# Feed-forward before its loop: VectorE's first turn written out, low parts of two token sums between its additions, two PSUM banks cleared by ScalarE

**Profiler page.** How to read it: one execution, slowest core, us unless ns; L and a number is a source line. 1 busy time by engine, 2 the same in 40 slices (tenths; PEclk the granted TensorE clock), 3 DMA queues, 4 the chain that set the end, 5 groups by cost and what they waited for, 6 DMA issues and landing times. The chain is left out here.

```text
span 3597.1 us, 86421 instructions
## 1 busy us (share of the span) xinstructions
PE 3376.4 (94%) x32938; PEld 2918.3 (81%) x32938; DVE 1733.8 (48%) x3396; ACT 1349.4 (38%) x2898; POOL 1686.0 (47%) x1512
## 2 busy tenths in 40 slices
PE   8999878888886999999999999999989999999999
PEld 8999767777775988888888887777768888888887
DVE  6113456666663284444444533333343744444444
ACT  5212444445542132333333434444453323333335
POOL 5434355555552544554545543344343445545455
PEclk9999999999997999999999999999999999999999
DMA  4422201111102311111111244444442111111111
GB/s 152 153 90 83 72 24 38 38 38 43 47 23 76 107 38 47 44 44 47 45 47 44 79 98 91 108 103 90 97 116 65 37 47 44 44 47 45 47 44 72
DMA packets 433025, 234.96 MB, mean 65 GB/s; under 512 B 191011, under 2 KB 417075, under 8 KB 431846
## 3 DMA queue, kind: packets, MB, share of 16 engines
q1 hardware_dynamic: 429170, 216.58, 21.5%
q10 hardware_dynamic: 3572, 14.33, 1.0%
HBM read 188.28 MB, written 47.80 MB: 66 GB/s over the span
## 5 line engine op out<-in xcount | busy, mean ns | idle before, releaser
L2528 DVE TENSOR_TENSOR H<-ps,H 128x512 f32<-128x512 f32 x608 | 419.5, 690 | 477.1 <-PE ps L2197 476.6
L2085 POOL TENSOR_TENSOR split<-work,split 128x512 fp32r<-128x512 f32 x280 | 382.9, 1373 | 504.2 <-ACT split L2356 497.0
L2197 PE MATMUL ps<-split,split 128*128 128x512 f32 x1824 | 516.6, 392 | 7.6 <-DVE H L2528 7.6
L2250 PE MATMUL ps<-xs,split 128*128 128x512 f32 x1920 | 513.7, 393 | 0.0
L1238 PE MATMUL ps<-arena 64*64 64x64 f32 (+2 forms) x8800 | 425.6, 236 | 50.2 <-DVE arena L1664 15.5
L2250 PEld LDWEIGHTS ps<-xs,split 128*128 128x128 f32 x1920 | 350.7, 189 | 68.5
L2197 PEld LDWEIGHTS ps<-split,split 128*128 128x128 f32 x1824 | 341.4, 189 | 79.2 <-DVE H L2528 8.5
L1238 PEld LDWEIGHTS ps<-arena 64*64 64x64 f32 x8800 | 320.1, 136 | 86.4 <-issue 34.3
L2250 PE MATMUL ps<-split,split 128*128 128x512 f32 x1440 | 367.2, 391 | 0.5 <-issue 0.5
L3111 PE MATMUL ps<-xs,split 128*128 128x384 f32 x1656 | 359.8, 353 | 2.6 <-POOL split L3025 2.6
L604 PE MATMUL ps<-mixed,wsplit_mix 128*128 128x384 f32 x1872 | 336.6, 342 | 11.5 <-DVE mixed L823 11.2
(11 more groups left out here) (319 smaller groups left out, 5865.6 us busy)
## 6 DMA issues: line engine op xcount, KB each, us to landing
work<-in_ffn_w_gu SPq DMA_DIRECT2D x168, 256.0 KB, 2.9
work<-in_ffn_w_down SPq DMA_DIRECT2D x168, 128.0 KB, 2.4
work<-in_cache_v SPq DMA_DIRECT2D x64, 256.0 KB, 3.8
work<-in_cache_k SPq DMA_DIRECT2D x256, 64.0 KB, 2.2
rkv_scratch<-lora ACTq DMA_DIRECT2D x24, 576.0 KB, 2.8
stage_mix<-in_rwkv_w_rkv SPq DMA_DIRECT2D x24, 512.0 KB, 3.7
work<-in_attn_w_qkv SPq DMA_DIRECT2D x24, 512.0 KB, 4.1
h_scratch<-H SPq DMA_DIRECT2D x2, 4608.0 KB, 12.5
```

What stands on the lines that cost most here:

```text
L2085: pool.tensor_tensor(w[1], frm, w[0].bitcast(F32), ALU.subtract).then_inc(u_lo, 1)
L2197: last = pe.matmul(full(DOWN + j % 2), w[part][:, (m % 2) * P:(m % 2 + 1) * P], mem.hid[xpart][:, SEG[h]], start=(a == 0), stop=(a == 2))
L2250: last = pe.matmul(full(to), unit(i)[part][:, k * P:(k + 1) * P], operand[xpart][:, k, :], start=(first and k == 0 and a == 0), stop=(k == ...
L2528: dve.tensor_tensor(at, full(DOWN + j % 2), at, ALU.add).then_inc(added, 1)
```

**Old kernel.**

| what | before |
|---|---|
| time, median of 3 | 3599.16 us (3599.12 to 3599.6) |
| the profiled execution's own time | 3598.85 us |
| its span in the trace | 3597.1 us |
| TensorE matmul busy | 3376.4 us (94%) |
| VectorE busy | 1733.8 us (48%) |
| ScalarE busy | 1349.4 us (38%) |
| GpSimd busy | 1686.0 us (47%) |
| granted TensorE clock, mean | 0.981 |

**Task.**

```python
def swiglu_ffn(x, w_gu, w_down):
    gate, up = jnp.split(x @ w_gu, 2, axis=-1)
    return (jax.nn.silu(gate) * up) @ w_down
...
    for layer in range(DEPTH):
...
        hp = hp + yp
        hs = hs + ys
        hp = hp + swiglu_ffn(rms_norm(hp, norm_ffn[layer]), ffn_w_gu[layer], ffn_w_down[layer])
        hs = hs + swiglu_ffn(rms_norm(hs, norm_ffn[layer]), ffn_w_gu[layer], ffn_w_down[layer])
```

**Modification.** VectorE no longer writes the four low parts of T3 and T4 ahead of its loop. Its first turn is written out: the low part of hidden half 1, the addition of tile 0, and then the four low parts one at a time with additions between them; the rest of that turn is as before, and the loop runs from the second turn. The two Y banks are cleared by ScalarE, which copies the identity matrix, spread four times, with a scale of 0: one bank after the plain block's second set of gates, the other just ahead of its loop. TensorE, GpSimd and the DMA queues have the same programs.

```diff
@@ scalar: functions
+            def y_zero(n):
+                act.activation(full(Y + n).rearrange("p (k n) -> p k n", k=4), spread(mem.ident[:, :], 4), ACT.Copy, scale=0.0).then_inc(y_zeroed, 1)
+
@@ scalar: ahead of the loop
             high(4, 1, (plain_done, 15))
+            act.wait_ge(gate_silu, 6)
+            y_zero(0)
             high_down(0, 5, (down_done, 18))
             act.wait_ge(t_lo, 4)
             t_high(T4F, T4, 7)
             hid_high(0, m0_ready, 2, (down_done, 23))
             high_down(1, 6, (down_done, 24))
             hid_high(2, m1_ready, 2, (down_done, 24))
+            y_zero(1)
             with act.Fori(1, TURNS) as g:
                 turn(g, False)
@@ vector: functions
-            def turn(g, last):
-                hid_low(1, hid_no(1, g))
-                if not last:
+            def first_turn():
+                hid_low(1, hid_no(1, 1))
+                adds(0, 1, 1)
+                for n, (values, operand, no) in enumerate(((T3F, T3, 1), (T4F, T4, 7))):
+                    for r in range(2):
+                        t_low(values, operand, r, no)
+                        adds(4 * n + 2 * r + 1, min(4 * n + 2 * r + 3, 8), 1)
+                turn(1, False, False)
+
+            def turn(g, last, start=True):
+                if start:
+                    hid_low(1, hid_no(1, g))
+                if last:
+                    y_add(0)
+                elif start:
                     adds(0, 8, g)
-                else:
-                    y_add(0)
                 rest(g)
@@ vector: ahead of the loop
             hid_low(2, 5)
-            t_low(T3F, T3, 0, 1)
-            t_low(T3F, T3, 1, 1)
-            dve.wait_ge(m1_ready, 2)
-            for n in range(2):
-                dve.memset(full(Y + n), 0.0).then_inc(y_zeroed, 1)
-            t_low(T4F, T4, 0, 7)
-            t_low(T4F, T4, 1, 7)
-            with dve.Fori(1, TURNS) as g:
+            first_turn()
+            with dve.Fori(2, TURNS) as g:
                 turn(g, False)
             turn(TURNS, True)
```

**Predicted.** The prediction took TensorE to bound the feed-forward turns; two stops and their clock falls, 3.8 + 3.9 + 2.5 + 2.6 = 12.8 us, off 3599.2 us gave 3586.4 us, between 3584 and 3591.5.

**Outcome.** About level: a run takes 0.24% less time than it did.

| | before | after |
|---|---|---|
| first comparison, median of 17 runs each | 3597.39 us (3592.43 to 3608.22) | 3589.48 us (3584.63 to 3595.93) |
| ratio after to before, 95% interval | | 0.9976 [0.997, 0.9983] |
| span of the profiled execution | 3597.1 us | 3585.3 us |

The kernel became faster by 0.24% (0.17% to 0.30%), or 8.6 us (6 to 11) of 3597.4 by the ratio; the two medians lie 7.9 us apart. One kernel's runs lie as much as 16 us apart, so a single span tells little of a change of this size; lengths of stretches within the traces tell more. The table cuts the spans at TensorE's instructions: "first turn" runs from the start of the two matmuls that bridge the gap ahead of it (L2314) to the start of its first transpose (L2256), "tail" is what follows the first matmul of the last block's down product.

What follows compares the result with a forecast made beforehand.

Steps and rivals of the forecast that it cites:

- Stop and clock: First turn, each layer: TensorE's stops of 3.8 and 3.9 us and clock falls of 2.5 and 2.6 us go.
- The new order in time: First turn, layer 0: first addition ends near 1344.3, before TensorE's 1345.8; then about 3 us work against some 4 us.
- The clears as a part of what held VectorE up: First turn, layer 0: VectorE clearing two banks, 1.02 us, delays its first addition; ScalarE has gaps for two clears.
- TensorE bounds what follows, so little is given back: After the first turns TensorE stays the bound, so nearly all of the 12.8 us reaches the total, 3586.4 us.

Runs made afterwards that it cites:

- second comparison: The changed kernel timed again with no edit, against the kernel before: 3585.29 us (median of 12) against 3596.3, ratio 0.9975 [0.9966, 0.9984].

**Why the prediction was right on the stop and the clock, and too high on the whole.**

The main cause: before, VectorE wrote the four low parts of the token sums T3 and T4 (each a subtraction of 128x1024) ahead of the first addition to H of the turn. So TensorE could not reuse a bank of the down product and stood still for 3.81 us in the first turn of each layer, and behind that its granted clock was 0.57. With additions between the low parts TensorE does not stop. The first turn went from 31.7 to 25.5 us in both layers, 12.5 us together; with the new order alone, and the clears back on VectorE, it was 25.5 us as well.

- **Stop and clock, forecast as 3.8 + 3.9 + 2.5 + 2.6 = 12.8 us: right.** With 17 matmuls whose result nothing reads in the place of the old kernel's stop the granted clock stayed at 1.00 and the first turn took 29.45 us. So some 4.0 us of each turn's 6.2 to 6.3 us were the stop, and 2.25 to 2.36 us the clock that fell behind it.
- **The new order in time, forecast with a first addition that ends at 1344.3 and TensorE at the third down tile (tile 2) at 1345.8: right on the tile, with less room than forecast.** That turn began 0.8 us later in the trace after; TensorE came at 1346.56, as forecast, and the addition ended at 1345.4, 0.3 us later than forecast, as the low part of the hidden half ahead of it took 1.08 us in place of 0.7. Behind it the forecast counted 3 us for a low part and two additions against some 4 us that TensorE needs for two tiles and six to nine other matmuls. The 4 us were on the high side: 15 matmuls at full clock took 3.4 us, and in the trace after TensorE came from one tile to the next but one in 3.1 to 4.2 us. The first low part took 2.03 us, not 1.7, as it met one of GpSimd's subtractions (the next, with GpSimd idle, took 1.21 us), and the next addition was just in time (a weight load waited 0.35 us). At that tile hardly any room was left, which the forecast did not see. With all four low parts behind one addition TensorE stopped again, for 3.34 us. The low parts themselves were 4 and 3 us ahead of the products that read them, against forecasts of some microseconds and 2 us.
- **The clears as a part of what held VectorE up: wrong, without harm to the sum.** The forecast named the 1.02 us in which VectorE cleared the two Y banks as a part of the delay. With the clears moved to ScalarE and the old order the stop was still 3.81 us and the ratio 1.0002 [0.9991, 1.0012]: the low part behind them went from 1.20 to 2.31 us, as it now met GpSimd's work.
- **"TensorE bounds what follows, so little is given back", and with it 3586.4 us from 3599.2: the step that the times do not bear out in full.** The medians were 3589.48 against 3597.39 us, a gain of 8.6 us by the ratio 0.9976 [0.997, 0.9983], where 12.8 of 3599.2 would be 0.9964. The gain is about two thirds of the forecast. The time lies in the range, and the starting point helped: 3599.2 us, the median of three runs, is 1.8 us above the median of 17. A second comparison gave 0.9975 [0.9966, 0.9984], with medians 11.0 us apart; the order alone, with the same first turns, gave 0.9967 [0.9956, 0.9978], with medians 12.8 us apart. In the first pair of traces 11.8 of the 12.5 us reach the span. The feed-forward up to its tail gives nothing back: from its first matmul to the first turn it took 67.5 us in all traces but for 68.1 us in one layer of the kernel before, and the stretches from the first turn to the tail (what follows the first matmul of the last block's down product) and the tail of layer 1 agree within 0.5 us. What is left is the stretch ahead of the first turn of layer 0, 1337.7 to 1345.0 us, and that from the tail of layer 0 through attention to the first turn of layer 1, 839.8 to 844.9 us. Between two traces of the changed kernel alone these two stretches differ by 6.5 and 3.1 us. Whether up to some 4 us are given back there, or the runs happened to fall so, stays open.

**What to carry to other kernels.**

Where a producer engine has work that is wanted early and work that is wanted late, write its first pass out and sort by when the consumer needs each result; moving the cheap instructions to another engine may give nothing, if they filled a wait. A stop of the busiest engine is to be priced with the clock behind it: here 2.3 us on top of 4.0, and 1.5 to 2.7 us in another run. For a gain of a few tenths of a per cent compare stretches of the traces, cut at the same instructions, beside the times.

**What the runs showed of the hardware.**

- A subtraction of 128x1024 with both operands in SBUF took 1.21 us on VectorE with GpSimd idle (1348.47 in the kernel after). Beside GpSimd's work in the kernel before, the one that began first kept its length: from 1340.60 VectorE took 1.21 us, GpSimd from 1340.70 2.26 us in place of 1.29, and VectorE's next, from 1341.73, 2.31 us. Additions to H with one operand in PSUM stayed at 0.68 to 0.69 us with GpSimd at work (in the kernel after 1344.71, GpSimd from 1344.97; 1354.15, GpSimd from 1353.70). The Trainium skill, "SBUF — State Buffer", section "Who interferes with whom", says that a VectorE instruction with two SBUF inputs contends with a GpSimd instruction that reads SBUF, and one with at most one SBUF input does not (outside the two-port modes); these rows agree.
- In these first turns the granted clock fell only where TensorE had stood idle: 0.57 behind a stop of 3.81 us, 1.00 throughout with the stop filled and in the kernel after. What the fall costs differs: in the kernel that only moved the clears to ScalarE the stop was 3.81 us in both layers, and the first turns were 32.13 us in layer 0 and 30.97 us in layer 1, 2.7 and 1.5 us more than with the stop filled. The matmuls right behind the stop already ran slowly in layer 0 (1.65 us for three), in layer 1 they did not (0.96 us): there the clock was 1.00 over the stop (2874.9 to 2878.8 us) and 0.59 over 2880.0 to 2883.9 us. The Trainium skill, "TensorE: Matmul & The Clock Gate", section "What's actually happening", gives the clock two levels, 1.2 GHz after idling and 2.4 GHz when busy; the mean of 0.50 over 1351 to 1357 us in that layer 0 agrees with the lower one.
